# Thirteen conditioning tiles of the attention moved from VectorE to GpSimd and ScalarE, with a reordered first stage and tree-shaped score maxima

## The chip, the cores and the metric

The kernel runs as one program on all 8 cores of one Trainium2 chip. Each core works on its own 132 of the 1056 tokens and nothing is exchanged between cores. The metric is the device time of the slowest core in microseconds. PE is TensorE (PEld its weight load), DVE is VectorE, ACT is ScalarE, POOL is GpSimd, SP is SyncE, which issues the DMAs here.

## The reference, cut to what matters

One layer of a streaming encoder for 1024 prompt frames and 32 frames of a running stream, in float32:

```python
mod = jax.nn.silu(c) @ w_ada + b_ada                       # (1024) @ (1024, 6144), once per stream
sh1, sc1, g1, sh2, sc2, g2 = jnp.split(mod[:, None, :], 6, axis=-1)
h = rms_norm(x, norm_mix_g) * (1 + sc1) + sh1
proj = h @ w_in                                            # c_q 768, c_kv 256, k_r 32, u, g_b, g_c 512 each
q = rms_norm(c_q, q_norm_g) @ w_uq                         # 8 heads of 64 + 32 (rotary)
kv = rms_norm(c_kv, kv_norm_g) @ w_ukv                     # 8 heads, keys 64 and values 64
p = softmax((q_nope @ k_nope + q_rope @ k_rope) * SM_SCALE, masked by chunk)
mix = concat(p @ v, g_b * conv(g_c * u)) @ w_out
x = x + g1 * mix
h = rms_norm(x, norm_ffn_g) * (1 + sc2) + sh2
x = x + g2 * ((silu(h @ w_gate) * (h @ w_up)) @ w_down)
y = rms_norm(x, final_norm_g)
```

## The kernel before, in words

**Stages.** Each core holds up to 1024 token slots (`XK`, 8 slabs of 128 features) and computes latents and keys for all of them, queries and the rest for its own 132. The order is: first stage (the `sc1` gains, then the latent and key projection `kv_product`, eight steps k over the slabs); the own tokens' latent columns; eighteen more panels of `w_in` with latent norm and convolution; values; the queries; eight heads; output projection; gate and up (44 panels); down (22 panels); final norm.

**Conditioning tiles.** `w_ada` comes in 48 tiles of 128x1024. The first 8 ("gain") are products on PE (`first_gain`, L526). The other 40 ("ada") are dot products with `COND`, the silu of the two conditioning vectors, spread over the partitions: `ada()` on DVE does a tile with two SCALAR_TENSOR_TENSOR of 128x1024 with an accumulated sum (L1151), one per stream. Before, all 40 are on DVE: 8 in the first stage (`EARLY_JUNK`), 2 among the panels, 4 behind the values, 3 between the rotations of the queries, 11 in the heads (one per head, two in heads 1, 3 and 6), 4 in the output projection, 8 in gate and up. The program also holds another way for a tile, used by none before: GpSimd writes the product of tile and vector into `PROD[st]` (L1523), ScalarE sums it with an accumulating copy (`add_ada`), and GpSimd may write `PROD[st]` again only after that sum (`ada_added`). There is one `PROD` buffer per stream, and both lie over `HI1` and `HI2`, the rounded weights of the first stage.

**First stage.** For each slab k, ACT writes a rounded copy scaled by the gain (`slot_hi`, L913), DVE the rest (`slot_lo`, L1188), PE multiplies with three weight panels, 18 products per k (L575 to L577), into a ring of three `XH`. ACT squares each slab and DVE adds the squares (L1196); their sums on PE (L593) give the token norms, which PE spreads (L558) before step k = 7. Gains of slabs 4 to 7 need the gain tiles 4 to 7.

**Heads.** Three engines loop over the heads h. PE: scores of 6 key tiles, the spread of the maxima of h-1 (L742), 2 more key tiles, values of h-2 (L756), keys of a later pair (L704 to L706), `turn_maxima(h)` (L734). ACT: three copies of the scores to `SS` (L1067), the exponential of h-1 (L1072), two copies of keys (L1059). DVE: `shift(h-1)` (L1412), `maxima(h)` (L1400, a reduction of 128x1056 to 128x132), `divide(h-2)` (L1422, L1424), `top_maxima(h)` (L1406), then the tiles of the head. `turn_maxima(h)` waits for `maxima(h)`, and PE runs its list in order, so the scores of h+1 wait for it.

**Order of transfers.** SP issues all loads in one written list (`load_order`); weight and conditioning tiles go round a ring of 12 buffers `RAW`, and a load waits until the tile 12 places before it has been used.

## Time and profile before

| | us |
|---|---|
| median of 3 runs | 383.76 (382.93 to 409.74) |
| profiled execution, its own time | 382.38 |
| its span on the slowest core (core 6) | 380.6 |
| cores in that execution | 375.9 to 380.6 |
| PE busy, PEld busy, DVE busy | 326.9, 297.6, 217.8 |
| ACT busy, POOL busy | 109.7, 6.9 |
| HBM read | 85.70 MB, 227 GB/s over the span |

Starts are in us from the span's start. In a timeline row the bracket tells how long the engine had been idle ahead of it and what released it. A float32 product of PE has two records, so "x12" is six products.

### The profile page before, as it was taken

The page shows a single profiled execution, that of the slowest core. Times are in us where ns is not written, and L with a number is a line of the kernel's source. Part 1 is how long each engine was busy: PE and PEld are TensorE (multiplying, and loading weights), DVE is VectorE, ACT ScalarE, POOL GpSimd, SP SyncE. Part 2 cuts the span into 40 slices and gives each one's busy share as a digit, 9 for nine tenths or more (in the row PEclk, how much of TensorE's full clock was granted, in tenths as well). Part 3 has the DMA queues.
Part 4 walks back from the last instruction along what each step waited for, and adds up shares of the span by engine and source line. Part 5 has one row for each costly group of instructions (what it writes and reads, how often), then busy time and mean ns, then how long its engine had stood idle before and what let it go on. Part 6 is the DMA issues. An engine that isn't in the chain of part 4 may idle for free.

```text
span 380.6 us, 6728 instructions; the slowest of 8 cores (375.9 to 380.6 us)
## 1 busy us (share of the span) xinstructions
PE 326.9 (86%) x2320; PEld 297.6 (78%) x2320; DVE 217.8 (57%) x415; ACT 109.7 (29%) x229; POOL 6.9 (2%) x13
## 2 busy tenths in 40 slices
PE   1969899779999996785969778799999999999991
PEld 0254688679998886774959677688999999999991
DVE  0164398955796769999897986935533540111012
ACT  1181543354321662353434211263000000000002
POOL 0000000000100000000000000000000000001010
PEclk9969989968999999997867969999999999999998
DMA  6999999534569827953221332997999999999701
GB/s 169 321 338 328 341 300 346 155 103 146 174 230 301 310 75 247 344 175 107 76 95 53 108 105 69 282 324 224 316 289 341 340 340 327 292 347 337 291 2 57
DMA packets 24704, 86.84 MB, mean 228 GB/s; under 512 B 2904, under 2 KB 3480, under 8 KB 24544
## 3 DMA queue, kind: packets, MB, share of 16 engines
q1 hardware_dynamic: 24672, 86.41, 69.4%
q8 instruction: 20, 0.33, 0.4%
q14 instruction: 12, 0.10, 0.1%
HBM read 85.70 MB, written 0.70 MB: 227 GB/s over the span
## 4 chain that ended last, share of the span: by engine, by line
PE 59%; DVE 21%; issue 12%; ACT 4%; DMA 2%; DVEq 1%; SPq 0%; ACTq 0%
PE PS L547 25%; PE PS L858 10%; DVE JUNK L1151 5%; PE PS L526 4%; PE PS L756 3%; DVE MP L1400 3%; DVE EARLY_JUNK L1151 2%; PE PS L721 2%; DVE SQS L1196 2%; DMA RAW<-w_ada 2%; PE PS L575 1%; PE PS L636 1%; PE PS L577 1%; PE PS L576 1%; DVE SS L1412 1%
## 5 line engine op out<-in xcount | busy, mean ns | idle before, releaser
L1151 DVE SCALAR_TENSOR_TENSOR JUNK<-RAW,COND 128x1024 f32<-128x1024 f32 x64 | 78.2, 1223 | 4.6 <-DVE MOD L1161 0.2
L547 PE MATMUL PS<-H,RAW 128*128 128x132 f32 x640 | 72.7, 276 | 0.5 <-ACT H L1113 0.3
L547 PEld LDWEIGHTS PS<-H,RAW 128*128 128x128 f32 x640 | 72.2, 190 | 1.0 <-issue 1.0
L858 PE MATMUL PS<-AB,RAW 128*128 128x132 f32 x352 | 40.6, 276 | 0.0
L858 PEld LDWEIGHTS PS<-AB,RAW 128*128 128x128 f32 x352 | 40.1, 190 | 0.0
L547 PE MATMUL PS<-HO,RAW 128*128 128x134 f32 (+1 forms) x288 | 36.1, 285 | 1.1 <-DVE MIX L1345 0.6
L547 PEld LDWEIGHTS PS<-HO,RAW 128*128 128x128 f32 x288 | 35.2, 197 | 1.6 <-issue 1.6
L1497 DVE TENSOR_TENSOR AB<-PS,SL 128x132 f32<-128x132 f32 x20 | 5.9, 296 | 44.8 <-PE PS L547 44.8
L1445 DVE SCALAR_TENSOR_TENSOR XN<-PS,MOD,X 128x32 f32<-128x32 f32 (+1 forms) x16 | 3.8, 281 | 36.9 <-PE PS L858 36.9
L575 PE MATMUL PS<-XH,HI 128*128 128x446 f32 x48 | 19.6, 409 | 5.7 <-DVE XH L1188 5.5
L1119 ACT ACTIVATE SL<-PS 128x132 f32<-128x132 f32 x20 | 5.6, 281 | 63.6 <-PE PS L547 63.6
L526 PE MATMUL PS<-RAW,CS 128*2 128x512 f32 x32 | 16.4, 667 | 8.0 <-DMA RAW<-w_ada 8.0
L721 PE MATMUL PS<-QT,KT 100*128 100x132 f32 x128 | 22.0, 322 | 1.3 <-ACT KT L1059 1.1
L721 PEld LDWEIGHTS PS<-QT,KT 100*128 100x128 f32 x128 | 19.1, 225 | 2.8 <-issue 2.8
L756 PE MATMUL PS<-SS,VV 128*128 128x132 f32 x128 | 20.5, 327 | 0.0
L1151 DVE SCALAR_TENSOR_TENSOR EARLY_JUNK<-RAW,COND 128x1024 f32<-128x1024 f32 x16 | 19.6, 1224 | 0.9
L756 PEld LDWEIGHTS PS<-SS,VV 128*128 128x128 f32 x128 | 19.9, 240 | 0.0
L577 PE MATMUL PS<-XH,KVL 128*128 128x446 f32 x48 | 18.8, 392 | 0.0
L576 PE MATMUL PS<-XH,HI 128*128 128x446 f32 x48 | 18.8, 392 | 0.0
L526 PEld LDWEIGHTS PS<-RAW,CS 128*2 128x2 f32 x32 | 2.7, 91 | 19.5 <-issue 19.5
L768 PE MATMUL PS<-MIX,RAW 128*128 128x132 f32 x128 | 16.7, 284 | 0.3 <-DVE MIX L1424 0.3
L575 PEld LDWEIGHTS PS<-XH,HI 128*128 128x128 f32 x48 | 10.0, 208 | 8.8 <-issue 8.0
(157 smaller groups left out, 440.3 us busy)
## 6 DMA issues: line engine op xcount, KB each, us to landing
RAW<-w_ada SPq DMA_DIRECT2D x48, 512.0 KB, 8.9
RAW<-w_gu SPq DMA_DIRECT2D x44, 512.0 KB, 11.4
RAW<-w_down SPq DMA_DIRECT2D x22, 512.0 KB, 15.0
RAW<-w_in SPq DMA_DIRECT2D x18, 512.0 KB, 4.7
XK<-x_slots SPq DMA_DIRECT2D x8, 512.0 KB, 20.0
RAW<-w_out SPq DMA_DIRECT2D x8, 512.0 KB, 3.2
RAW<-w_uq SPq DMA_DIRECT2D x8, 384.0 KB, 6.4
RAWK<-w_in SPq DMA_DIRECT2D x3, 512.0 KB, 11.8
```

The lines of the kernel that those rows point to most:

```text
L526: mm = pe.matmul(PS[0:2, ROW_BANK, :], CS[:, k, :], RAW[g % NRAW][:, i * HS:(i + 1) * HS], start=k == 0, stop=k == KD - 1)
L547: mm = pe.matmul(dst, RAW[raw_of(s)][:, k * P:(k + 1) * P], t, start=k == 0, stop=k == len(tokens) - 1)
L575: pe.matmul(dst, HI[i][:, c], XH[k % RING][:, 0, xs], start=k == 0, stop=False)
L576: pe.matmul(dst, HI[i][:, c], XH[k % RING][:, 1, xs], start=False, stop=False)
L577: mm = pe.matmul(dst, KVL[i][:, c], XH[k % RING][:, 0, xs], start=False, stop=k == KD - 1)
L721: mm = pe.matmul(PS[:, 3 + t // 3, (t % 3) * W:(t % 3 + 1) * W], KT[0:QC, h % 4, t * P:(t + 1) * P], QT[0:QC, h, :], start=True, stop=True)
L756: mm = pe.matmul(PS[:, VALUE_BANKS[h % 2], 0:W], VV[:, t, h // 2, VH * (h % 2):VH * (h % 2) + 2 * VH], SS[h % 3][:, t, :], start=t == 0, s ...
L768: mm = pe.matmul(PS[:, bank, 0:W], RAW[raw_of(S_OUT + m)][:, k * P:(k + 1) * P], MIX[:, k, :], start=k == NPAIR, stop=k == NPAIR - 1)
L858: mm = pe.matmul(PS[:, m % TILES, 0:W], RAW[raw_of(s)][:, b % 8 * P:(b % 8 + 1) * P], AB[:, k, :], start=k == 0, stop=k == NF - 1)
L1151: dve.scalar_tensor_tensor(junk_of(n)[:], RAW[g % NRAW][:], 1.0, COND[:, st, :], ALU.mult, ALU.mult, accum_out=MOD[:, tile_of(n), st:st + ...
L1196: dve.tensor_tensor(SQS[:], SQ[0][:] if k == 1 else SQS[:], SQ[k % 2][:], ALU.add).then_inc(squares_summed, 1)
L1400: dve.tensor_reduce(MP[:, h % 2, :], SS[h % 3][:].rearrange("p t q -> p q t"), AX_X, ALU.max).then_inc(max_part, 1)
```

## The change

Four things are changed together.

1. **First stage.** SP issues gain tile 0 ahead of the identity; the weight panels 1 and 2 come behind gain tile 4; the conditioning vectors `COND` come behind gain tile 6, two tiles later than before; the slabs are listed anew. PE computes gain 4 before step 0, gains 5 and 6 after step 0 and gain 7 after step 1 (before: 4 after step 0, 5 to 7 after step 1). Slab 0 is rounded in two halves, so that PE can start on the first. ACT rounds slab 3 before it keeps the second gain row, and DVE's list puts the second gains behind slab 3 and half of tile 1, and spreads tiles 1 and 2 in halves.
2. **Query stage.** Five tiles on DVE behind the values instead of four, none between the rotations instead of three.
3. **Maxima.** One reduction becomes three pairwise maxima (128x528, 128x264, 128x132), each waiting for the one before.
4. **Heads.** Thirteen tiles instead of eleven (two in heads 1, 2, 3, 4 and 6), all by way of GpSimd and ScalarE: ACT's list gets one or two `add_ada` at the end of each head, POOL's list 26 products, DVE's list none.

```diff
-ADA_FIRST, ADA_PANELS, ADA_VALUES, ADA_UQ, ADA_OUT, ADA_LAST = KD, 2, 4, 3, 4, KD
-ADA_HEAD = (1, 3, 6)
+ADA_FIRST, ADA_PANELS, ADA_VALUES, ADA_OUT, ADA_LAST = KD, 2, 5, 4, KD
+ADA_HEAD = (1, 2, 3, 4, 6)
 GAIN_AFTER = ADA_OUT + 1
 AHEAD = 2
 Y_PARTS = ((0, 5), (5, KD))
 N_ADA = 5 * KD
-FROM_HEADS = ADA_FIRST + ADA_PANELS + ADA_VALUES + ADA_UQ
...
-    return [], pooled + alone
+    return sorted(pooled + alone), []
...
-    order = [("gain", n) for n in range(HALF_KD + 1)] + [("ada", next(ada))] + [("gain", n) for n in range(HALF_KD + 1, KD)]
+    order = [("gain", n) for n in range(KD - 1)] + [("ada", next(ada)), ("gain", KD - 1)]
...
-        if h < ADA_VALUES + ADA_UQ - 1:
+        if h < ADA_VALUES - 1:
...
-WEIGHTS_AFTER = {("gain", HALF_KD - 1): range(N_KV)}
-SLOTS_AFTER = {("gain", 3): (1,), ("gain", 4): (2,), ("gain", 7): (3,), ("ada", 1): (4, 5), ("ada", 2): (6, 7)}
+WEIGHTS_AFTER = {("gain", 3): (0,), ("gain", 4): (1, 2)}
+SLOTS_AFTER = {("gain", 3): (0,), ("gain", 4): (1,), ("gain", 6): (2,), ("gain", 7): (3,), ("ada", 1): (4, 5), ("ada", 2): (6, 7)}
...
+        MT = at("MT", [P, 4, W], F32, hhl0 + 28800)
...
-            sp.dma_start(IDENT[:], d_ident).then_inc(ident_loaded, 16)
...
+                if (kind, n) == ("gain", 0):
+                    sp.dma_start(IDENT[:], d_ident).then_inc(ident_loaded, 16)
...
-                    if i == 0:
-                        sp.dma_start(XK[:, 0], d_x[:, 0]).then_inc(x_loaded[0], 16)
-                if (kind, n) == ("gain", HALF_KD):
+                if (kind, n) == ("gain", 6):
...
+            first_gain(4)
             for k in range(KD):
                 kv_product(k)
-                for n in {0: (4,), 1: (5, 6, 7)}.get(k, ()):
+                for n in {0: (5, 6), 1: (7,)}.get(k, ()):
                     first_gain(n)
...
-                pe.wait_ge(x_lo, k + 1)
+                pe.wait_ge(x_lo, k + 2 if k else 1)
...
-                act.activation(XH[k % RING][:, 0, :], XK[:, k, W:NS], ACT.Copy, scale=A1[:, k, 1:2]).then_inc(x_hi, 1)
+                for a, b in ((0, HN), (HN, NO)) if k == 0 else ((0, NO),):
+                    act.activation(XH[k % RING][:, 0, a:b], XK[:, k, W + a:W + b], ACT.Copy, scale=A1[:, k, 1:2]).then_inc(x_hi, 1)
...
             slot_hi(2)
             square_slots(2)
+            slot_hi(3)
             keep_row(1)
-            slot_hi(3)
             square_slots(3)
...
+                for _ in range(1 + (h in ADA_HEAD)):
+                    add_ada()
...
-                dve.wait_ge(x_hi, k + 1)
                 dve.wait_ge(gain_ready, k // HALF_KD + 1)
-                dve.scalar_tensor_tensor(XH[k % RING][:, 1, :], XK[:, k, W:NS], A1[:, k, 1:2], XH[k % RING][:, 0, :].bitcast(F32),
-                                         ALU.mult, ALU.subtract).then_inc(x_lo, 1)
+                for n, (a, b) in enumerate(((0, HN), (HN, NO)) if k == 0 else ((0, NO),)):
+                    dve.wait_ge(x_hi, k + 2 if k else n + 1)
+                    dve.scalar_tensor_tensor(XH[k % RING][:, 1, a:b], XK[:, k, W + a:W + b], A1[:, k, 1:2],
+                                             XH[k % RING][:, 0, a:b].bitcast(F32), ALU.mult, ALU.subtract).then_inc(x_lo, 1)
...
             slot_lo(2)
             ada()
             add_squares(2)
-            first_gain(1)
             slot_lo(3)
             add_squares(3)
-            ada()
+            half_ada()
+            first_gain(1)
             add_squares(4)
             slot_lo(4)
+            half_ada()
             add_squares(5)
             slot_lo(5)
-            ada()
+            half_ada()
             add_squares(6)
             slot_lo(6)
+            half_ada()
             add_squares(7)
             ada()
...
                 rotate_query(h)
-                if h < ADA_UQ:
-                    ada()
...
-                dve.tensor_reduce(MP[:, h % 2, :], SS[h % 3][:].rearrange("p t q -> p q t"), AX_X, ALU.max).then_inc(max_part, 1)
+                dve.tensor_tensor(MT[:], SS[h % 3][:, 0:4, :], SS[h % 3][:, 4:8, :], ALU.max).then_inc(max_step, 1)
+                dve.wait_ge(max_step, 2 * h + 1)
+                dve.tensor_tensor(MT[:, 0:2, :], MT[:, 0:2, :], MT[:, 2:4, :], ALU.max).then_inc(max_step, 1)
+                dve.wait_ge(max_step, 2 * h + 2)
+                dve.tensor_tensor(MP[:, h % 2, :], MT[:, 0, :], MT[:, 1, :], ALU.max).then_inc(max_part, 1)
...
-                for _ in range(1 + (h in ADA_HEAD) if h < HEADS else 0):
-                    ada()
```

SP, the first transfers. `RAW_43` to `RAW_54` are the ring's twelve buffers, `RAWK` the weight panels of the first stage. Before:

```order
L466 DMA VEC<-vectors 128x185
L467 DMA IDENT<-ident 128x128
L490 DMA RAW_43<-w_ada 128x1024
...
L492 DMA RAWK_138<-w_in 128x1024
L494 DMA XK<-x_slots 128x1024
L492 DMA RAWK_139<-w_in 128x1024
L492 DMA RAWK_140<-w_in 128x1024
L498 DMA XK<-x_slots 128x1024
L490 DMA RAW_47<-w_ada 128x1024
L496 DMA COND<-cond 128x2048
```

With the change, from the weight panel on:

```order
L496 DMA RAWK_138<-w_in 128x1024
L500 DMA XK<-x_slots 128x1024
L492 DMA RAW_47<-w_ada 128x1024
L496 DMA RAWK_139<-w_in 128x1024
L496 DMA RAWK_140<-w_in 128x1024
L500 DMA XK<-x_slots 128x1024
L492 DMA RAW_48<-w_ada 128x1024
L492 DMA RAW_49<-w_ada 128x1024
L498 DMA COND<-cond 128x2048
```

Gain tile 4 (`RAW_47`) moved ahead of two weight panels, and `COND` now has gain tiles 5 and 6 ahead of it.

ACT, heads 2 and 3: copies of the scores, exponential of the head before, copies of keys. Before:

```order
L1067 ACTIVATE SS_104<-PS 128x396 x2
L1067 ACTIVATE SS_104<-PS 128x264
L1072 ACTIVATE SS_146<-SS_146 128x1056
L1059 ACTIVATE KT<-PS 64x512 x2
L1067 ACTIVATE SS_145<-PS 128x396 x2
```

With the change, the same stretch:

```order
L1073 ACTIVATE SS_104<-PS 128x396 x2
L1073 ACTIVATE SS_104<-PS 128x264
L1078 ACTIVATE SS_146<-SS_146 128x1056
L1065 ACTIVATE KT<-PS 64x512 x2
L899 ACTIVATE PROD_59,MOD<-PROD_59 128x1024
L899 ACTIVATE PROD_60,MOD<-PROD_60 128x1024
L899 ACTIVATE PROD_59,MOD<-PROD_59 128x1024
L899 ACTIVATE PROD_60,MOD<-PROD_60 128x1024
```

Four sums now stand between the keys of a head and the scores of the next, which follow them on ACT.

DVE, heads 6 and 7, from the second last maxima. Before:

```order
L1406 TENSOR_REDUCE MXC<-PS 66x2
L1151 SCALAR_TENSOR_TENSOR JUNK,MOD<-RAW_44,COND 128x1024 x2
L1151 SCALAR_TENSOR_TENSOR JUNK,MOD<-RAW_45,COND 128x1024 x2
L1412 TENSOR_TENSOR SS_145<-SS_145,PS 128x1056
L1400 TENSOR_REDUCE MP<-SS_146 128x132
```

With the change:

```order
L1423 TENSOR_REDUCE MXC<-PS 66x2
L1429 TENSOR_TENSOR SS_145<-SS_145,PS 128x1056
L1413 TENSOR_TENSOR MT<-SS_146 128x528
L1415 TENSOR_TENSOR MT<-MT 128x264
L1417 TENSOR_TENSOR MP<-MT 128x132
```

The tiles left DVE, and the maxima are three operations with two inputs in SBUF instead of one with one.

## Rows read from the trace of the kernel before

**Rows 1.** chain that ended last, whole kernel (page, part 4): share by engine

```profile
PE 59%; DVE 21%; issue 12%; ACT 4%; DMA 2%; DVEq 1%; SPq 0%; ACTq 0%
```

**Rows 2.** timeline, PE, first 68 us: start, duration, what, [idle before <- releaser]

```profile
33.58 5.31 PE L526 MATMUL PS<-RAW,CS 128*2 128x512 f32 x12
45.61 0.44 PE L575 MATMUL PS<-XH,HI 128*128 128x446 f32 x1 [1.86 <-DVE XH L1188]
67.17 0.44 PE L575 MATMUL PS<-XH,HI 128*128 128x446 f32 x1
```

**Rows 3.** timeline, ACT and DVE, 26 to 59 us

```profile
26.05 1.92 ACT L929 ACTIVATE COND<-COND 128x2048 f32<-128x2048 f32 x1 [0.54 <-DMA COND<-cond]
29.06 1.15 DVE L1188 SCALAR_TENSOR_TENSOR XH<-XK,A,XH 128x892 fp32r<-128x892 f32 x1 [2.22 <-ACT XH L913]
43.85 0.17 DVE L1178 TENSOR_TENSOR MOD<-PS,VEC 128x8 f32<-128x8 f32 x1 [10.02 <-PE PS L537]
58.07 1.22 DVE L1196 TENSOR_TENSOR SQS<-SQS,SQ 128x1024 f32<-128x1024 f32 x1
```

**Rows 4.** by stretch: us, busy PE, PEld, DVE, ACT, POOL; PEclk, DMA share, GB/s

```profile
22.00:46.00 24.00, 21.75 (x80) 13.99 (x81) 11.37 (x15) 11.75 (x12) 0.00 (x0) 0.91 1.00 340
194.60:204.70 10.10, 10.10 (x44) 9.48 (x45) 8.25 (x11) 2.55 (x5) 0.00 (x0) 0.55 0.16 52
204.70:211.60 6.90, 5.59 (x47) 5.24 (x46) 6.28 (x9) 3.67 (x6) 0.00 (x0) 1.00 0.24 78
```

**Rows 5.** timeline, PE and DVE, query stage

```profile
137.99 1.23 DVE L1151 SCALAR_TENSOR_TENSOR JUNK<-RAW,COND 128x1024 f32<-128x1024 f32 x1
140.06 4.21 PE L547 MATMUL PS<-CN,RAW 128*128 128x132 f32 x36
141.68 0.29 DVE L1384 TENSOR_TENSOR QR<-PS,TRIG 32x132 f32<-32x132 f32 x1 [2.46 <-PE PS L547]
147.70 1.97 PE L721 MATMUL PS<-QT,KT 100*128 100x132 f32 x16
153.94 2.06 DVE L1400 TENSOR_REDUCE MP<-SS 128x132 f32<-128x1056 f32 x1
```

**Rows 6.** timeline, PE, attention heads 1 and 7

```profile
164.67 0.38 PE L734 MATMUL PS<-IDENT,MP 128*66 128x128 f32 x2 [0.62 <-DVE MP L1400]
221.59 0.61 PE L734 MATMUL PS<-IDENT,MP 128*66 128x128 f32 x2 [4.35 <-DVE MP L1400]
229.64 1.96 PE L756 MATMUL PS<-SS,VV 128*128 128x132 f32 x16
```

**Rows 7.** by line, DVE: shapes, count | busy, mean ns | idle before

```profile
L1151 DVE SCALAR_TENSOR_TENSOR JUNK<-RAW,COND 128x1024 f32<-128x1024 f32 x64 | 78.2, 1223 | 4.6 <-DVE MOD L1161 0.2
L1400 DVE TENSOR_REDUCE MP<-SS 128x132 f32<-128x1056 f32 x8 | 16.2, 2028 | 0.6 <-ACT SS L1067 0.6
L1289 DVE TENSOR_TENSOR SQL<-SQL 128x446 f32<-128x446 f32 x2 | 1.2, 624 | 1.7 <-ACT SQL L973 1.6
L1497 DVE TENSOR_TENSOR AB<-PS,SL 128x132 f32<-128x132 f32 x20 | 5.9, 296 | 44.8 <-PE PS L547 44.8
```

**Rows 8.** by line, ACT

```profile
L918 ACT ACTIVATE HI<-RAWK 128x1024 fp32r<-128x1024 f32 x3 | 3.0, 1046 | 9.0 <-DMA RAWK<-w_in 9.0
L1067 ACT ACTIVATE SS<-PS 128x396 f32<-128x396 f32 (+1 forms) x24 | 11.0, 464 | 15.9 <-PE PS L721 15.7
L1072 ACT ACTIVATE SS<-SS 128x1056 f32<-128x1056 f32 x8 | 8.7, 1084 | 21.2 <-DVE SS L1412 21.2
L1059 ACT ACTIVATE KT<-PS 64x512 f32<-64x512 f32 x16 | 9.4, 590 | 8.8 <-PE PS L706 8.5
```

**Rows 9.** timeline, POOL and a DVE row beside it

```profile
101.94 1.81 POOL L1516 MEMSET VV<- 128x2048 f32 x1 [101.26 <-DVE CKV L1305]
102.87 1.22 DVE L1151 SCALAR_TENSOR_TENSOR JUNK<-RAW,COND 128x1024 f32<-128x1024 f32 x1
337.15 0.62 POOL L1527 TENSOR_SCALAR H<-XN,VEC 128x132 f32<-128x132 f32 x1 [233.40 <-DVE XN L1445]
```

26 lines of the change are left out of this document (16 added, 10 removed).

## The prediction

> **What bounds it now.** I read the chain that ended last first: PE holds 59% of it, DVE 21%, waiting between instructions 12% [rows 1]. So DVE's share can be won only where PE waits for it. The timeline shows three such places.
>
> In the first stage PE reaches step 3 at 45.61 after waiting for DVE [rows 2]. DVE itself sat idle for 10.02 us until 43.85 [rows 3], because the second gains need gain tiles 5 to 7, which PE takes in one piece of 5.31 us (1.77 each) [rows 2]. From there DVE's list (squares, rounding rests, tiles) sets the pace up to step 7 at 67.17 [rows 2].
>
> In the query stage DVE waits 2.46 us for the first query, then puts a tile between the rotations, and the first maxima start only at 153.94 [rows 5].
>
> In the heads PE waits for the maxima: 4.35 us ahead of head 7's turn [rows 6], with DVE busy 8.25 of 10.10 us in one head and 6.28 of 6.90 in the next [rows 4]. After such a wait PE runs at a granted clock of 0.55, that is mostly at 1.2 GHz, for a head: 10.10 us of busy time where the head after it, at 1.00 (2.4 GHz), has 5.59 [rows 4]. ACT is busy 2.55 and 3.67 us there, POOL not at all.
>
> **The change, part by part,** against the profiled execution's 382.38 us (span 380.6; the median of the runs is 383.76, 0.4% above it).
>
> *First stage.* COND lands two tiles later. A tile is 524 KB, at 340 GB/s [rows 4] 1.54 us, so its silu starts at 26.05 + 3.1 = 29.1 [rows 3], ends at 31.1, slab 2 is rounded by 32.1 (1.0, as the 1.05 of 128x1024 in rows 8 for fewer columns), and DVE starts its rest at 32.2 instead of 29.06 [rows 3]. What comes earlier in the change (the identity, the half of slab 0, gain 4 in PE's idle time) only gives PE room ahead of that. From 32.2 DVE has up to the last sum of squares: five rests of 1.1, six sums of 1.15, six halves of a tile at 1.34 (1.22 plus the accumulator and the wait), gains 0.5: 5.5 + 6.9 + 8.0 + 0.5 = 20.9, so it ends at 53.1. Before it ended at 58.07 + 1.22 = 59.3 [rows 3]. The 10 us of idle time are gone because the second gains now need one gain tile behind step 1 and stand behind work that needs none. That is 6.2; PE has steps 1 to 5 done by then within a microsecond, so I take **-6.0**. The order behind it (reciprocal, tile, rest of slab 7, tiles, own columns) is the same, and PE and DVE pass the shift on. Bounds: 0 (loads late) and -8.
>
> *Query stage,* told in the times of before. The fifth tile (2.7 us) fills the 2.46 us wait: +0.2. Three tiles of 2.68 between the rotations go: DVE could be 8.0 earlier. Then PE is late: three queries take 4.21, so 1.4 each, a head's scores 1.97 [rows 5]. Queries 2 and 3 follow their banks at 142.7 and 144.2, the scores run 145.7 to 147.7, the copies end at 148.2, and the maxima start at 148.3 instead of 153.94. Up to the turn of head 1, PE has in a row: queries 4 and 5, keys, head 1's scores, queries 6 and 7, keys; that ends at 159.4 instead of 164.67 [rows 6]: **-5.3**. One tile's sums are on ACT in between and cost nothing there: ACT ends the copies of head 1 at 157.1.
>
> *Maxima.* 128x446 take 0.624, 128x132 0.296 [rows 7], so 1.04 ns per column: 528 take 0.71, 264 take 0.43, 132 take 0.30; with two waits for a semaphore, 0.17 each, a head's maxima take 1.78 instead of 2.03. Where ACT sets the pace, this is hidden.
>
> *Heads.* DVE loses 11 tiles, ACT gets 26 sums, POOL 26 products. Two prices are in no row. A sum: a copy of 128x1024 is 1.05 [rows 8], DVE's tile 1.34 with its accumulator; bounds 1.05 and 1.34, I take 1.25. A product: POOL's one write of 2048 columns took 1.81, 0.88 ns a column, so 0.9 us for 1024 is the lower end; 128x132 took 0.62 [rows 9], in proportion 4.8 us for 1024, the upper end. 0.62 less 132 x 0.88 ns leaves 0.5 fixed; two inputs at 0.9 each on top make 2.3. I take 2.4, near the middle and nearest to the 2048-column row, which is the one of this length.
>
> In a head with two tiles ACT sums both buffers, and POOL can fill the first again only after its sum: sum, product, product, sum, with the other two sums beside the products. That is 2 x 1.25 + 2 x 2.4 + 0.4 for semaphores = 7.7 us in which ACT stands, ahead of the next head's copies. ACT's head is then 1.3 (three copies, 0.464 mean, overlapping) + 1.0 (exponential, 1.084) + 1.2 (two copies of keys, 0.590 each) [rows 8] + 7.7 = 11.2. PE's work of a head is 6.9 at the full clock [rows 4], so **ACT waiting for POOL sets the pace** in heads 1 to 4 and 6.
>
> The sums of head 1 start at 161.8 (keys at 159.4, an exponential with its table, copies of keys), head 2's copies end at 170.9, then three heads of 11.2: 204.5. Head 5 has one tile: 6.0 on ACT, but PE's way from the maxima through turn, scores and copies is 7.7 after a pause: 212.2. Head 6 has no keys: 1.0 + 7.7 + 1.3 = 10.0: 222.2. Maxima and turn of head 7: 224.3. From the turn of head 1 that is 64.9 us instead of 221.59 - 164.67 = 56.9 [rows 6]: **+8.0**. From there to the last values (229.64 [rows 6], 8.05 us) nothing changes: before, DVE's tile there was hidden behind PE.
>
> *Behind it* the lists are the same; the last head tile's buffer is free at about 222, well before its panel is needed.
>
> **Sum:** 382.38 - 6.0 - 5.3 + 8.0 = **379.1 us**. A tenth of a microsecond in the product is 5 x 2 x 0.1 = 1.0 in the time, and so is a tenth in the sum. At the product's lower end PE's 6.9 a head takes over and the heads gain 10: 361; at the upper end it is 379.1 + 24 = 403. The Trainium skill, GPSIMD Engine Reference, section Elementwise (side-by-side cycle accounting), measured 4497 ns for a product of 2048 columns; half of it, an estimate, is 2.25, and the sum would be 377.6.
>
> **Rivals.**
>
> *Turn-taking (slower).* Maxima, rotations and DVE's tiles read two inputs in SBUF, as POOL's products do. If one must wait for the other, the three steps of the maxima can each meet a product. Where ACT waits 7.7 us a head, up to some 5 us of that are covered. Not covered: the first tile's two products against the five tiles behind the values (4.8), and the last maxima, which start while a product of the next tile runs (3 x 2.4 = 7.2): 379.1 + 12.0 = 391.1; if heads 0 and 5 pay as well, 397. It decides from the point where head 7's maxima take over 4 us. For it: nothing in the trace; against it: a DVE tile took 1.22 beside POOL's fill [rows 9], but that reads nothing. By this rule the Trainium skill, SBUF — State Buffer, section Who interferes with whom, speaks against this change: a VectorE instruction with two SBUF inputs and a GpSimd one that reads SBUF exclude each other for a whole instruction. No run shown here has such a pair.
>
> *Fast products.* At 1.6 us a head with two tiles costs ACT 9.6 and the sum is 379.1 - 8.0 = 371.1. For it: 0.88 ns a column in one row. Against it: 0.5 fixed and two inputs.
>
> *Slow products.* At 3.2, +8: 387.1. For it: the 132-column row in proportion.
>
> *First stage not passed on.* Weight panels 1 and 2 and COND are later in the list; if they or the slabs hold up DVE by 3 to 4 us, the time is 382.5.
>
> **How the numbers follow.** Forecast 0.44 (375 to 383.5 by a product of 2.1 to 2.7 and a sum of 1.1 to 1.34), turn-taking 0.26, fast 0.14, slow 0.08, first stage 0.08. The range 371 to 394 leaves out half of the fast case and a third of turn-taking. A difference of 2% of 383.76 (7.7 us) is about what can be told from none: faster means below 376.1, which is the fast case, a fifth of the forecast's and little else, 0.25; slower means above 391.4: half of turn-taking and the tail of slow products with it, 0.22; within 0.53.
>
> **What would show it.** Step 7 of the first stage near 61 instead of 67.17; the turn of head 1 near 153.5 (159.4 less 6.0); ACT's sums in heads 1 to 4 spread over about 7.7 us, with waits for POOL between them; turns 11 us apart; POOL products of 2.3 to 2.5. Wrong are: products away from 2.4, maxima with gaps between their three steps or DVE rows longer than in rows 7 (turn-taking), a first stage whose DVE still idles for COND, or a PE granted the lower clock in more heads than before.

## The result

The changed kernel took 392.87 us (median of 4 runs, 392.1 to 394.17) against 383.35 us for the kernel before: a ratio of 1.026, 95% interval 1.0235 to 1.0286, **slower**. In a later set on another chip it was 1.035 (1.032 to 1.039). The forecast was 379.1 us, 1.2% faster than before. The time lies in its range, but in the turn-taking rival (391.1), which had a chance of 0.26; a slower kernel had 0.22. In some executions a part of the chip runs disturbed; every ratio leaves these runs out, and a kernel that met them often has a median that says less than its ratio.

The page of the profiled execution (392.1 us, span 390.2 on core 2), parts 2, 4 and 5. In part 5 the columns are count | busy us, mean ns | idle before, and what ended it:

```profile
POOL 0000000000100410779938660000000000001110
PEclk9998998889999979979587598899999999999998
PE 51%; issue 15%; DVE 15%; ACT 6%; DMA 6%; SPq 2%; POOL 2%; DVEq 1%; ACTq 0%; POOLq 0%
L1538 POOL TENSOR_TENSOR PROD<-RAW,COND 128x1024 f32<-128x1024 f32 x26 | 62.8, 2445 | 69.1 <-ACT PROD L899 35.3
L1158 DVE SCALAR_TENSOR_TENSOR JUNK<-RAW,COND 128x1024 f32<-128x1024 f32 x38 | 50.4, 1326 | 2.8 <-DVE MOD L1173 0.2
L899 ACT ACTIVATE PROD<-PROD 128x1024 f32<-128x1024 f32 x26 | 27.3, 1050 | 14.7 <-POOL PROD L1538 14.7
L1413 DVE TENSOR_TENSOR MT<-SS 128x528 f32<-128x528 f32 x8 | 13.8, 1728 | 17.9 <-ACT SS L1073 17.9
L739 PE MATMUL PS<-IDENT,MP 128*66 128x128 f32 x16 | 3.5, 306 | 23.8 <-DVE MP L1417 23.8
```

PE's share of the chain fell from 59% to 51%, DVE's from 21% to 15% [rows 1], and POOL has only 2%: a reader who looks for POOL as the bound does not find it. Two rows give it away. PE waits 23.8 us for the maxima ahead of its turns, where it waited 13.3 us before, and the first step of those maxima, 128x528, takes 1728 ns in the mean. By the row of 128x446 (0.624) [rows 7] it should take 0.71. DVE's tile is longer too, 1326 instead of 1223 ns [rows 7].

The timeline of DVE and POOL shows which ones. First behind the values, then the maxima of heads 1 and 3, with the products beside them:

```profile
131.73 1.23 DVE L1158 SCALAR_TENSOR_TENSOR JUNK<-RAW,COND 128x1024 f32<-128x1024 f32 x1
133.06 3.23 DVE L1158 SCALAR_TENSOR_TENSOR JUNK<-RAW,COND 128x1024 f32<-128x1024 f32 x1
136.40 3.18 DVE L1158 SCALAR_TENSOR_TENSOR JUNK<-RAW,COND 128x1024 f32<-128x1024 f32 x1
139.69 1.23 DVE L1158 SCALAR_TENSOR_TENSOR JUNK<-RAW,COND 128x1024 f32<-128x1024 f32 x1
...
132.42 6.08 POOL L1538 TENSOR_TENSOR PROD<-RAW,COND 128x1024 f32<-128x1024 f32 x2 [33.81 <-DMA RAW<-w_ada]
...
155.48 1.25 DVE L1429 TENSOR_TENSOR SS<-SS,PS 128x1056 f32<-128x1056 f32 x1 [1.25 <-PE PS L747]
158.23 0.73 DVE L1413 TENSOR_TENSOR MT<-SS 128x528 f32<-128x528 f32 x1 [1.50 <-ACT SS L1073]
159.07 2.41 DVE L1415 TENSOR_TENSOR MT<-MT 128x264 f32<-128x264 f32 x1
163.82 2.30 DVE L1403 TENSOR_TENSOR QT<-QR,QR 32x132 f32<-32x132 f32 x1 [0.17 <-DVE QR L1400]
...
183.09 2.58 DVE L1413 TENSOR_TENSOR MT<-SS 128x528 f32<-128x528 f32 x1 [4.54 <-ACT SS L1073]
186.14 0.43 DVE L1415 TENSOR_TENSOR MT<-MT 128x264 f32<-128x264 f32 x1 [0.47 <-DVE MT L1413]
186.68 2.25 DVE L1417 TENSOR_TENSOR MP<-MT 128x132 f32<-128x132 f32 x1
...
156.04 5.15 POOL L1538 TENSOR_TENSOR PROD<-RAW,COND 128x1024 f32<-128x1024 f32 x2 [17.54 <-ACT PROD L899]
163.63 9.37 POOL L1538 TENSOR_TENSOR PROD<-RAW,COND 128x1024 f32<-128x1024 f32 x4 [2.44 <-ACT PROD L899]
```

Every long DVE row but one adds about 2 us, whatever its size (264 columns 2.41, 132 columns 2.25, 32x132 2.30), and all of them have two operands in SBUF. The exception (195.16, 528 columns in 1.18) began 0.6 us before the end of a product. The subtraction of the maxima has one in PSUM, and it stays at 1.25 beside a product (155.48). POOL waits too: two products take 4.7 us alone and 6.08 and 5.15 where a DVE row lies ahead of one. Over the trace DVE's rows are 18 us longer than free: 8.1 at the first step, 2.0 each at the second, the third and the rotations, 4.0 at two value-stage tiles. Not every row that could meet a product is blocked, since the engine that comes second only waits for the instruction in progress.

TensorE then pays a second time, most of all in the queries. Here is PE's timeline between the values and the scores with the turn of head 5, and then the view by stretch (columns as in rows 4) for the queries and from the turn of head 2 to that of head 6:

```profile
141.84 5.62 PE L550 MATMUL PS<-CN,RAW 128*128 128x132 f32 x24 [4.05 <-DVE QR L1400]
...
213.30 0.61 PE L739 MATMUL PS<-IDENT,MP 128*66 128x128 f32 x2 [7.89 <-DVE MP L1417]
```

```profile
141.80:147.30 5.50, 5.46 (x25) 5.50 (x26) 2.00 (x7) 0.27 (x1) 0.00 (x0) 0.50 0.65 258
...
174.80:189.20 14.40, 6.02 (x45) 5.22 (x46) 8.10 (x8) 9.79 (x19) 12.38 (x6) 0.85 0.28 96
189.20:199.50 10.30, 10.30 (x44) 9.55 (x45) 5.89 (x9) 4.33 (x8) 6.57 (x3) 0.54 0.32 104
199.50:213.30 13.80, 5.91 (x46) 5.24 (x44) 5.20 (x7) 10.65 (x19) 9.67 (x5) 0.84 0.15 53
213.30:223.00 9.70, 9.70 (x46) 9.40 (x47) 5.04 (x8) 4.74 (x10) 6.05 (x3) 0.52 0.26 90
```

After PE's pause of 4.05 us the granted clock is 0.50 (1.2 GHz), and 24 matmuls take 5.62 us instead of the 2.87 they take later at 2.4 GHz. In the heads a long stretch (14.40 and 13.80 us, PE busy 6), which ends in a wait for the maxima (8.32 and 7.89 us), is followed by a head at 0.54 or 0.52, in which PE is busy all the time for the same work. But before, the trace had two such heads as well, the one of rows 4 at 0.55 and this one, behind waits of 3.14 and 4.17 us:

```profile
175.70:185.00 9.30, 9.17 (x44) 8.68 (x45) 8.03 (x10) 2.58 (x5) 0.00 (x0) 0.63 0.17 57
```

Between the turns of heads 1 and 7 PE is busy for 45.9 us instead of 43.6 (medians over the cores). So in the heads the low clock costs about 2 us more than before; the rest of their loss is waiting.

### The profile page after: what moved, and what is told of

The parts are those of the page before. It is cut to its first block, busy times and chain, and to the rows that moved or that the text cites. A ratio compares the mean times of both kernels' runs of the same rounds, so it can differ in the third digit from the quotient of the medians.

```text
span 390.2 us, 6850 instructions; the slowest of 8 cores (384.6 to 390.2 us)
## 1 busy us (share of the span) xinstructions
PE 330.6 (85%) x2320; PEld 300.5 (77%) x2320; DVE 200.9 (51%) x380; ACT 136.7 (35%) x282; POOL 69.7 (18%) x39
## 3 DMA queue, kind: packets, MB, share of 16 engines
q1 hardware_dynamic: 24672, 86.41, 66.8%
## 4 chain that ended last, share of the span: by engine, by line
PE 51%; issue 15%; DVE 15%; ACT 6%; DMA 6%; SPq 2%; POOL 2%; DVEq 1%; ACTq 0%; POOLq 0%
PE PS L550 25%; PE PS L863 10%; DMA RAW<-w_ada 6%; PE PS L761 4%; PE PS L726 3%; DVE MT L1413 2%; DVE JUNK L1158 2%; DVE EARLY_JUNK L1158 2%; POOL PROD L1538 2%; ACT SS L1073 1%; SPq L492 1%; DVE MT L1415 1%; ACT XA L1104 1%; PE PS L641 1%; ACT PROD L899 1%
## 5 line engine op out<-in xcount | busy, mean ns | idle before, releaser
L1538 POOL TENSOR_TENSOR PROD<-RAW,COND 128x1024 f32<-128x1024 f32 x26 | 62.8, 2445 | 69.1 <-ACT PROD L899 35.3
L1158 DVE SCALAR_TENSOR_TENSOR JUNK<-RAW,COND 128x1024 f32<-128x1024 f32 x38 | 50.4, 1326 | 2.8 <-DVE MOD L1173 0.2
L899 ACT ACTIVATE PROD<-PROD 128x1024 f32<-128x1024 f32 x26 | 27.3, 1050 | 14.7 <-POOL PROD L1538 14.7
L1542 POOL TENSOR_SCALAR H<-XN,VEC 128x132 f32<-128x132 f32 x8 | 4.9, 615 | 147.5 <-DVE XN L1460 147.5
L1127 ACT ACTIVATE SL<-PS 128x132 f32<-128x132 f32 x20 | 5.6, 282 | 63.5 <-PE PS L550 63.5
L528 PE MATMUL PS<-RAW,CS 128*2 128x512 f32 x32 | 17.9, 712 | 9.2 <-DMA RAW<-w_ada 9.1
L739 PE MATMUL PS<-IDENT,MP 128*66 128x128 f32 x16 | 3.5, 306 | 23.8 <-DVE MP L1417 23.8
L1413 DVE TENSOR_TENSOR MT<-SS 128x528 f32<-128x528 f32 x8 | 13.8, 1728 | 17.9 <-ACT SS L1073 17.9
L761 PE MATMUL PS<-SS,VV 128*128 128x132 f32 x128 | 22.3, 347 | 0.0
L761 PEld LDWEIGHTS PS<-SS,VV 128*128 128x128 f32 x128 | 21.5, 258 | 0.3 <-issue 0.2
L739 PEld LDWEIGHTS PS<-IDENT,MP 128*66 128x66 f32 x16 | 1.5, 120 | 25.8 <-issue 25.5
```

Of the source, the lines that this page charges most:

```text
L528: mm = pe.matmul(PS[0:2, ROW_BANK, :], CS[:, k, :], RAW[g % NRAW][:, i * HS:(i + 1) * HS], start=k == 0, stop=k == KD - 1)
L739: mm = pe.transpose(PS[0:W // 2, SUMS, n * P:(n + 1) * P], MP[:, h % 2, n * W // 2:(n + 1) * W // 2], IDENT[:])
L761: mm = pe.matmul(PS[:, VALUE_BANKS[h % 2], 0:W], VV[:, t, h // 2, VH * (h % 2):VH * (h % 2) + 2 * VH], SS[h % 3][:, t, :], start=t == 0, s ...
L899: act.activation(PROD[st][:], PROD[st][:], ACT.Copy, accum_out=MOD[:, tile_of(n), st:st + 1]).then_inc(ada_added, 1)
L1127: act.activation(SL[:, j % 2, :], PS[:, j % 2, 0:W], ACT.Silu).then_inc(gate_done, 1)
L1158: dve.scalar_tensor_tensor(junk_of(n)[:], RAW[g % NRAW][:], 1.0, COND[:, st, :], ALU.mult, ALU.mult, accum_out=MOD[:, tile_of(n), st:st + ...
```

## The experiments

All edits are to the changed kernel unless another is named. Beside the ratio to the kernel before, three readings are used, each a median over the eight cores: the start of PE's turn of head 0 (of its weight load), the time from there to the turn of head 7 (called *the heads*), and the end. The heads depend little on the chip's clock (65.4 us in the kernel before and in *front_only*, on chips where the kernel before took 383 and 405 us). The turn of head 0 depends on it more: one and the same kernel has it at 147.7 us (*all_on_dve*) and at 144.6 (*all_on_dve_again*). *front_only*, *all_on_dve*, *one_reduction* and *one_input* ran on the chip with 405 us, so their turn of head 0 is to be read as some 3 us too late.

### What each part of the change brings

**front_only**: the kernel before with the new first stage. **front_query**: with the new query stage too. **all_on_dve** and **all_on_dve_again**: and with the three-step maxima, so the changed kernel but for GpSimd:

```diff
-    return sorted(pooled + alone), []
+    return [], pooled + alone
...
-                for _ in range(1 + (h in ADA_HEAD)):
-                    add_ada()
...
                     top_maxima(h)
+                for _ in range(1 + (h in ADA_HEAD) if h < HEADS else 0):
+                    ada()
```

> The kernel before with the changed first stage alone (load order, halves of slab 0 and of the conditioning tiles, place of IDENT and of the slabs); value stage, query stage, reduction and the ten pooled-by-nobody tiles of the heads as before. The changed kernel began the value stage 5.1 us earlier than before and still ended 9.5 us later. Theory 1 (turn-taking of GpSimd's products with VectorE's operations on two SBUF operands is the loss, the new first stage is a gain that lasts): 383.4 - 5.1 = 378 us, up to 380 if a later load eats a part. Rival (the earlier first stage is eaten by a later wait, loads above all): 382 to 384 us. If the new first stage hurts by itself: above 386 us.

> The kernel before with the changed first stage and the changed query stage (no conditioning tile between the queries, one more in the value stage, thirteen in the heads, all on VectorE) and the maxima as one reduction: nothing on GpSimd or ScalarE. It separates the prediction's first two terms from the rest: prediction 11.3 us earlier at the turn of head 0 (6.0 + 5.3). Medians over cores so far: before 155.0, first stage alone 152.3, with query stage and three-step maxima 144.6 us. Expected 145 us for head 0 (10 us earlier), the heads 63.5 us plus 8 x 0.4 = 66.7 us (thirteen tiles on VectorE in place of ten), the time 0.975 to 0.985 of the kernel before.

> The changed kernel with one thing undone: all thirteen tiles of the heads are computed by VectorE after each head's division, GpSimd and ScalarE have none. First stage, value and query stage, and the three-step maxima stay. Theory 1 (turn-taking): every three-step maximum takes its free lengths 0.71 + 0.43 + 0.30 = 1.44 us (mean in the changed kernel 1.73 + 0.68 + 0.54 = 2.95 us), the value stage's tiles 1.23 us each; the time is 383.4 - 5.1 (first stage) - 5.3 (query stage) + 3 x 2.46 (tiles more on VectorE) - 8 x 0.6 (maxima) = 375.6 us, between 371 and 379. Theory 2 (the new front, query stage or maxima are the loss, not the work on GpSimd): 388 us or more.

> The version with all thirteen tiles on VectorE (GpSimd and ScalarE have none), a second time, on the chip of this set, to be compared with the mixes. In its first trace: head 0's turn at 145 to 151 us, the heads' turns 64.7 us, 0.978 of the kernel before with all runs counted. Expected again 0.97 to 0.98; the mix with the late start should be up to 1 per cent faster if turn-taking costs it little, and slower if VectorE's half tiles meet every product.

| kernel | of the kernel before | turn of head 0 | heads |
|---|---|---|---|
| before | 1 | 155.0 | 65.4 |
| front_only | 0.989 (0.986 to 0.993) | 152.3 | 65.4 |
| front_query | no interval; two runs of 372.64 and 374.19 us beside 381.85 to 387.02 | 144.3 | 66.5 |
| all_on_dve_again | 0.969 (0.965 to 0.974) | 144.6 | 63.5 |
| changed kernel, again | 1.035 (1.032 to 1.039) | 150.9 | 79.1 |

(*all_on_dve*, on the chip with the lower clock, has no interval: medians of 396.44 and 405.46 us, 0.978.) So the first stage and the query stage together do what the forecast said (10.7 us at the turn of head 0), the three steps give 3.0 us in the heads (66.5 to 63.5), and the whole loss comes with the products on GpSimd and their sums on ScalarE: 6.3 us ahead of head 0 and 15.6 us in the heads. Theory 2 of *all_on_dve* (388 us) is out. Its theory 1 has the size right, but this pair of runs does not tell an exclusion from any other cost of the products. (The expectations count ten tiles in the heads of the kernel before; there are eleven.)

**before_three_steps**: the kernel before with the maxima in three steps.

> The kernel before with one thing changed: the maxima of a head in three steps instead of one reduction (free lengths 0.71 + 0.43 + 0.30 us and two waits of 0.1 us, 1.65 us, against 2.03 us). No product stands beside them. Prediction's step: 0.25 to 0.4 us per head on TensorE's wait for the maxima, 2 to 3 us in all, 380 us. If the step is hidden: 382.5 us. Were it slower than before, the three steps would cost by themselves.

The ratio is 0.997 (0.989 to 1.005), the heads 61.0 instead of 65.4 us. The steps had their free lengths:

```profile
L1403 DVE TENSOR_TENSOR MT<-SS 128x528 f32<-128x528 f32 x8 | 5.6, 702 | 0.3 <-ACT SS L1070 0.3
L1405 DVE TENSOR_TENSOR MT<-MT 128x264 f32<-128x264 f32 x8 | 3.5, 433 | 1.2 <-DVE MT L1403 0.5
L1407 DVE TENSOR_TENSOR MP<-MT 128x132 f32<-128x132 f32 x8 | 2.4, 296 | 0.8
```

They cost nothing by themselves. What they bring in the whole time this run leaves open, as its interval holds both no gain and the expected 3 us.

### What excludes what

**one_reduction**: the maxima as one reduction, as before.

```diff
-                dve.tensor_tensor(MT[:], SS[h % 3][:, 0:4, :], SS[h % 3][:, 4:8, :], ALU.max).then_inc(max_step, 1)
...
+                dve.tensor_reduce(MP[:, h % 2, :], SS[h % 3][:].rearrange("p t q -> p q t"), AX_X, ALU.max).then_inc(max_part, 1)
```

> The changed kernel with the maxima of a head as one reduction, as before (one SBUF operand; 2.03 us), and thirteen tiles on GpSimd and ScalarE. Theory 1 (turn-taking needs two SBUF operands on VectorE's side): the reduction keeps 2.03 us beside a product, so VectorE's maxima take 8 x 2.03 = 16.2 us instead of 8 x 2.95 = 23.6 us, and the time falls by about 7 us from 392.9 to 386 us (384 to 389); the two value-stage tiles stay at 3.2 us. Theory 2 (ScalarE's 14.7 us of waits for GpSimd set the pace of the heads, whatever VectorE does): the waits stay and the time stays within 2 us of 392.9, or rises with the longer free length. Theory 3 (GpSimd's product slows every VectorE operation): the reduction is stretched to 4 us or more, and the time is 395 us or more.

It was 0.994 of the kernel before (0.990 to 0.999). The reduction keeps its length beside products, 2.07 instead of 2.03 us [rows 7]; DVE and POOL of core 0, then the group:

```profile
171.70 2.06 DVE L1413 TENSOR_REDUCE MP<-SS 128x132 f32<-128x1056 f32 x1 [5.63 <-ACT SS L1073]
164.39 9.35 POOL L1534 TENSOR_TENSOR PROD<-RAW,COND 128x1024 f32<-128x1024 f32 x4 [2.93 <-ACT PROD L899]
```

```profile
L1413 DVE TENSOR_REDUCE MP<-SS 128x132 f32<-128x1056 f32 x8 | 16.6, 2072 | 22.7 <-ACT SS L1073 22.7
L899 ACT ACTIVATE PROD<-PROD 128x1024 f32<-128x1024 f32 x26 | 27.3, 1052 | 15.0 <-POOL PROD L1534 15.0
```

The four products from 164.39 to 173.74 cover the whole reduction, and neither is longer. The heads fell from 79.1 to 70.4 us, with ScalarE's 15.0 us of waits untouched: theory 1 holds, theory 3 falls, and theory 2 is wrong in that the waits stay and the time does not. The gain, 1.026 or 1.035 to 0.994, is 12 us or more, where theory 1 had 7.

**one_input** and **fills** change what POOL reads. In the first the tiles of the heads lack the conditioning's factor, in the second they are left out; both are there for their rows only.

```diff
-                    pool.tensor_tensor(PROD[st][:], RAW[g % NRAW][:], COND[:, st, :], ALU.mult).then_inc(ada_product, 1)
+                    pool.tensor_scalar(PROD[st][:], RAW[g % NRAW][:], 1.0, None, ALU.mult).then_inc(ada_product, 1)
```

> The changed kernel with GpSimd reading one SBUF operand instead of two: RAW times the constant 1.0 into PROD in place of RAW times COND, so the conditioning's factor is left out of the thirteen tiles of the heads. Theory 1 as the Trainium skill's page SBUF — State Buffer, section Who interferes with whom, would have it, and as the changed kernel's rows suggest (an operation of VectorE with two SBUF operands waits for GpSimd's whole instruction, whatever GpSimd computes): the three-step maxima still show single lengths near one GpSimd instruction, and the time follows that instruction's length: if it takes 1 to 1.3 us, VectorE waits half as long, 383 to 388 us. Rival (the wait comes from GpSimd's two reads at once): VectorE's maxima take 0.71, 0.43 and 0.30 us each time, the two value-stage tiles 1.23 us, and the time is 372 to 378 us.

```diff
+                    for part in range(2):
+                        pool.memset(PROD[st][:], 0.5).then_inc(fill_step, 1)
+                        pool.wait_ge(fill_step, 4 * i + 2 * st + part + 1)
-                    pool.tensor_tensor(PROD[st][:], RAW[g % NRAW][:], COND[:, st, :], ALU.mult).then_inc(ada_product, 1)
+                    pool.memset(PROD[st][:], 0.5).then_inc(ada_product, 1)
```

> The changed kernel with each product on GpSimd replaced by three fills of the product buffer with a constant (no SBUF operand is read, 2.7 us for the three by the rows of a fill of twice the size, 1.81 us), so the conditioning tiles of the heads are left out. The product with two SBUF operands kept VectorE's operations off for up to 2.1 us, the one-operand form for 0.65 us at most. If it is reading that excludes VectorE: all of VectorE's two-operand operations at their free length (0.71, 0.43, 0.30, 0.29 and 1.23 us), head 0's turn 4 us earlier, the heads at 72 to 76 us (a chain of 2.8 us per product, as the one-operand form's 73.6). If any GpSimd instruction excludes VectorE: the value-stage tiles and the maxima's steps are stretched by up to 0.9 us each, the heads above 76 us.

The value-stage tiles of *one_input* with its POOL row and the maxima of a head with theirs, then the value-stage tiles of *fills*, both core 0:

```profile
127.77 1.23 DVE L1158 SCALAR_TENSOR_TENSOR JUNK<-RAW,COND 128x1024 f32<-128x1024 f32 x1
129.11 1.86 DVE L1158 SCALAR_TENSOR_TENSOR JUNK<-RAW,COND 128x1024 f32<-128x1024 f32 x1
131.08 1.23 DVE L1158 SCALAR_TENSOR_TENSOR JUNK<-RAW,COND 128x1024 f32<-128x1024 f32 x1
132.42 1.86 DVE L1158 SCALAR_TENSOR_TENSOR JUNK<-RAW,COND 128x1024 f32<-128x1024 f32 x1
128.53 6.41 POOL L1538 TENSOR_SCALAR PROD<-RAW 128x1024 f32<-128x1024 f32 x2 [34.48 <-DMA RAW<-w_ada]
...
149.36 0.71 DVE L1413 TENSOR_TENSOR MT<-SS 128x528 f32<-128x528 f32 x1 [1.10 <-ACT SS L1073]
150.17 1.08 DVE L1415 TENSOR_TENSOR MT<-MT 128x264 f32<-128x264 f32 x1
147.17 5.53 POOL L1538 TENSOR_SCALAR PROD<-RAW 128x1024 f32<-128x1024 f32 x2 [12.23 <-ACT PROD L899]
```

```profile
129.18 1.23 DVE L1159 SCALAR_TENSOR_TENSOR JUNK<-RAW,COND 128x1024 f32<-128x1024 f32 x1
130.52 1.23 DVE L1159 SCALAR_TENSOR_TENSOR JUNK<-RAW,COND 128x1024 f32<-128x1024 f32 x1
131.85 1.23 DVE L1159 SCALAR_TENSOR_TENSOR JUNK<-RAW,COND 128x1024 f32<-128x1024 f32 x1
128.65 2.03 POOL L1540 MEMSET PROD<- 128x1024 f32 x2 [33.93 <-DMA RAW<-w_ada]
130.80 0.95 POOL L1542 MEMSET PROD<- 128x1024 f32 x1
```

Beside fills no DVE row is longer, though they cover 129 to 133 us with gaps of only 0.12 us: writing alone excludes nothing. Beside the one-operand form a DVE tile waits 0.63 us, not the form's whole length, which is 2.77 us, more than the product's 2.36. In the maxima the first step begins 2.2 us into such an instruction and keeps its 0.71 us; the second begins 0.26 us into the next and waits 0.65. So neither theory of *one_input* came out: its wait is neither a whole instruction nor nothing, and my length for it (1 to 1.3 us) was wrong by a factor of two. The Trainium skill, SBUF — State Buffer, section Who interferes with whom, says that a VectorE instruction with two SBUF inputs contends with a GpSimd instruction that reads SBUF and not with one that only writes it, and that one with at most one SBUF input, outside VectorE's two-port modes, does not contend. With that rule the rows of the product, the reduction and the fills all agree. The same page of the Trainium skill, section SBUF: two separate sides, says that whoever starts first holds the shared ports for the whole instruction. That fits the product (a wait of 2 us, 2.36 long), not the one-operand form (0.63 of 2.77).

*fills* was 1.000 of the kernel before (0.998 to 1.003); *one_input* has no interval (medians of 407.32 and 405.46 us). With fills the heads took 76.0 us at 3.04 us per buffer (2.03, 0.95 and a wait), with *one_input* 74.6 at 2.77, and head 0's turn in *fills* came at 143.4. So even without any exclusion the chain of GpSimd and ScalarE makes the heads long. The forecast had 1.0 us for each tenth in the product: on top of the 62.3 us from the turn of head 1 to that of head 7 in *reduction_late* (below), whose products take 2.37, that gives 69.0 for *fills* and 66.3 for *one_input*, an estimate; measured are 68.9 and 66.8.

### Where the loss sits: buffers, maxima, start

The yardstick of this set is the changed kernel itself:

> The changed kernel itself, word for word, on the chip that carries this set: the yardstick for the other three. Every theory expects the first-to-last turn of the heads' maxima (head 0 to head 7 on TensorE) at 79 us as in its first trace, against 65 us in the kernel before, and a ratio to the kernel before of 1.02 to 1.03.

Its heads were 79.1 us; the ratio was a little over what was expected, 1.035.

**four_buffers**: GpSimd may run two tiles ahead of ScalarE.

```diff
+        PROD += [at("PROD2", [P, D], F32, top_hi0), at("PROD3", [P, D], F32, o + 12288)]
...
-                    if i:
-                        pool.wait_ge(ada_added, 2 * i - 1 + st)
+                    if i == 1 and st == 0:
+                        pool.wait_ge(v_kept, KT_TILES)
+                    if i >= 2:
+                        pool.wait_ge(ada_added, 2 * i - 3 + st)
```

> The changed kernel with four product buffers instead of two: GpSimd may run two tiles ahead of ScalarE's sums (the second tile not before the values are kept). ScalarE waited 14.7 us for GpSimd in the changed kernel, up to 2.6 us at a time. Theory 2 (that pair's handshake sets the pace of the heads): ScalarE's waits fall below 5 us and the heads' 79 us to about 70, 8 us or more off the time. Theory 1 (turn-taking sets it): products only move to earlier places beside VectorE's operations; the waits of ScalarE fall, but VectorE's three-step maxima still average over 2.5 us (free: 1.44), the heads keep 74 to 82 us, and the time changes by -5 to +2 us.

**late_start**: the first product waits for the fourth query (not the sixth, as a half sentence of its expectation has it).

```diff
             pool.memset(VV[:, :, :, VH:2 * VH], 1.0).then_inc(v_ones, 1)
+            pool.wait_ge(q_ready, HEADS - UQ_LATE)
```

> The changed kernel, but GpSimd begins its first product only when six rotated queries' first part is in place (it waits for the fourth query), so that no product stands beside the value stage's tiles. Theory 1 (turn-taking): both value-stage tiles that took 3.23 and 3.18 us take 1.23 us, TensorE's 4.05 us pause ahead of the queries goes, with it the queries' 5.62 us for two at the low clock (2.87 us at the high one); head 0 turns 4.0 to 6.7 us earlier; the heads' 79 us stay or grow by up to 4 us, since the first tile is no longer computed ahead: 2 to 6 us less than the changed kernel. Theory 2 (the pace of the GpSimd and ScalarE pair alone decides, from the first product to the last sum): a product chain that starts later ends later, the time is 0 to 6 us more.

The groups of *four_buffers* (core 4), and TensorE's queries in *late_start* (core 7):

```profile
L902 ACT ACTIVATE PROD<-PROD 128x1024 f32<-128x1024 f32 x26 | 27.1, 1047 | 1.4 <-POOL PROD L1543 1.4
L1418 DVE TENSOR_TENSOR MT<-MT 128x264 f32<-128x264 f32 x8 | 15.0, 1874 | 1.2 <-DVE MT L1416 0.5
```

```profile
136.04 5.88 PE L550 MATMUL PS<-CN,RAW 128*128 128x132 f32 x48
```

*four_buffers* is the run that changed my mind. ScalarE's waits went (14.7 to 1.4 us), the maxima got longer still (0.94, 1.87 and 1.03 us in the mean, 3.84 in sum instead of 2.95), and yet the heads fell to 71.5 us. Its own theory 1 expected 74 to 82, theory 2 about 70. So the handshake (GpSimd may write a buffer again only when ScalarE has summed it) is a second part of the loss. In *late_start* the queries run as one piece at the high clock (48 matmuls in 5.88 us, 24 took 5.62), head 0's turn comes 5 us earlier (145.9), and the heads give back 2.3 (81.4), as theory 1 had it.

The pairs and all three together:

> Of the three remedies, four buffers and the one reduction; the first product as early as in the changed kernel. If the remedies in the heads act together and the late start acts on the value stage alone: head 0's turn at 150 to 154 us (two value-stage tiles at 3.2 us), the heads 59 to 63 us, about 371 to 373 us, 0.97 to 0.975 of the kernel before. If the late start is what brought the heads from 70 to 61.3 us: heads 68 us or more and 0.99.

> Of the three remedies, the one reduction and the late start, with two product buffers. If the two-buffer handshake is a part of the loss of its own: the heads' turns about 70 us (69.5 with the reduction alone), head 0's turn at 146 us: 0.98 to 0.99 of the kernel before. If without VectorE's stretched steps the handshake costs nothing: 61 to 64 us and 0.96.

> Of the three remedies, four buffers and the late start, with the maxima in three steps. If turn-taking at the maxima is a part of its own: the heads' turns 71 us (71.4 with four buffers alone), head 0's turn at 146 us: 0.98 to 0.99 of the kernel before. If with four buffers the stretched steps lie beside other work: 61 to 64 us and 0.96.

> All thirteen tiles on GpSimd and ScalarE as in the changed kernel, with the three remedies together: four product buffers, the maxima as one reduction (one SBUF operand) and the first product after the fourth query. Measured apart, from the turn of head 0 to that of head 7: changed kernel 79.3 us, four buffers 71.4, one reduction 70 (before: 65.4), and the late start moved head 0's turn from 152 to 148 us. If turn-taking and the two-buffer handshake are two parts of one loss and both must go: 62 to 67 us, head 0 at 146 to 148 us, so 0.965 to 0.985 of the kernel before. If they are the same loss told twice (either remedy takes away all there is): 70 us again, 0.99 to 1.00 of the kernel before.

| first product | buffers | maxima | turn of head 0 | heads | of the kernel before |
|---|---|---|---|---|---|
| early | 2 | three steps | 150.9 | 79.1 | 1.035 (1.032 to 1.039) |
| early | 4 | three steps | 149.8 | 71.5 | 1.009 (1.004 to 1.014) |
| early | 2 | reduction | 153.4 | 70.4 | 0.994 (0.990 to 0.999) |
| early | 4 | reduction | 150.6 | 60.1 | 0.962 (0.952 to 0.972) |
| late | 2 | three steps | 145.9 | 81.4 | 1.025 (1.017 to 1.033) |
| late | 4 | three steps | 148.4 | 79.4 | no interval; two runs of 388.08 and 390.25 us beside 382.14 to 385.74 |
| late | 2 | reduction | 145.3 | 69.8 | 0.974 (0.964 to 0.985) |
| late | 4 | reduction | 146.9 | 61.3 | 0.959 (0.954 to 0.963) |

With the early start the two remedies add up: 8 to 10 us for the buffers, 9 to 11 for the reduction, 19 together. So the loss has two causes in series, the exclusion at the maxima and the two-buffer handshake, and not one told twice. With the late start four buffers help only where the maxima are a reduction (8.5 us against 2.0). There the exclusion is the larger part, 18 us: in *four_late* on core 0 all three steps of a head were seen blocked or pushed back (0.99, 2.40 and 2.26 us at 170.78), and neither theory of that run (71 us, or 61 to 64) had its 79.4. The late start moves head 0's turn by 4 to 5 us (8.1 in the rows with the reduction and two buffers, of which some 3 are the chip of *one_reduction*), but by 1.4 us with four buffers and three steps, where it also costs 7.9 us in the heads.

*four_one_late* has the lowest time of the case: **366.84 us, 0.959 of the kernel before**; *four_reduction* (0.952 to 0.972) cannot be told from it. Its stretches on core 2 say what bounds it now:

```profile
167.80:175.70 7.90, 6.05 (x45) 5.26 (x46) 4.92 (x6) 7.85 (x16) 7.90 (x5) 1.00 0.30 104
175.70:185.10 9.40, 6.05 (x44) 5.24 (x45) 4.98 (x6) 7.55 (x15) 9.40 (x5) 1.00 0.37 115
194.20:201.60 7.40, 5.87 (x48) 5.30 (x47) 5.03 (x6) 6.95 (x13) 7.40 (x4) 1.00 0.43 144
```

From 161.13 us to its last product POOL is busy without a gap (7.90 of 7.90, 9.40 of 9.40): now it is the products themselves. Ahead of that POOL has a gap of 4.20 us, in a head in which ACT is busy 10.26 of 10.70 us.

**four_values**: four buffers, reduction, and the first product when the values are kept.

> Four buffers and the one reduction, and GpSimd's first product when the values are kept (the last value tile's copy), between the early start (head 0 at 150.6, heads 60.1 us) and the one behind the fourth query (146.9 and 61.3 us). If only the value stage's tiles were in the way: head 0 at 145 to 147 us and 60 us for the heads, 0.95 to 0.96 of the kernel before. If products beside the queries hold up the rotations (two SBUF operands of 32 x 132, 0.29 us free) and so the queries: 148 us or more and no gain.

0.968 (0.957 to 0.979), head 0 at 149.7, heads 59.7 us: no better. It does not decide its question, since the copies of the values end before DVE's last value-stage tiles, and two of these were still blocked (mean 1325 ns). Whether products beside the queries alone cost anything stays open.

### A mix

**split_reduction**: one tile per head on GpSimd, five on VectorE, the reduction. **split_late**: with the late start.

```diff
-    return sorted(pooled + alone), []
+    return pooled, alone
...
-                for _ in range(1 + (h in ADA_HEAD)):
-                    add_ada()
+                add_ada()
...
+                if h in ADA_HEAD:
+                    ada()
```

> One tile per head on GpSimd and ScalarE (eight), the five others on VectorE behind the divisions of heads 1, 2, 3, 4 and 6, and the maxima as one reduction with one SBUF operand, which a product did not stretch (2.07 us). Theory 1: only the ten half tiles on VectorE (two SBUF operands, 1.23 us) can meet a product; at most one each, 2 us, half of them: 10 us of VectorE's time, of which little lies on TensorE's path. Compared with the kernel before: five tiles instead of ten on VectorE (-12.3 us of its time), first and query stage as in the changed kernel. Forecast 0.955 to 0.975 of the kernel before, faster than all thirteen on VectorE (0.978). Theory 2 (GpSimd with ScalarE sets the pace): one tile per head is 4.7 us of products against a head's 9 us, so no wait there either; same number. If it comes out at 0.985 or more, VectorE's half tiles meet products more often than that and the turn-taking also spoils the mix.

> One tile per head on GpSimd and ScalarE and five on VectorE with the reduction, as in the run before of that name, and GpSimd's first product not before the fourth query. In the run without the wait core 0 had head 0's turn at 150.8 us, 63.5 us for the heads' turns and 156.4 us behind them; two value-stage tiles and five of VectorE's half tiles took 3.2 instead of 1.2 us. Turn-taking theory: the two of the value stage go, the turn of head 0 comes 4 to 5 us earlier, the heads keep 62 to 65 us: 0.96 to 0.975 of the kernel before, about 4 us below the version without the wait. Rival (the later products come into the heads and give it back): no change against that version.

*split_late* was 0.970 (0.964 to 0.976), with heads of 63.3 us; *split_reduction* has no interval (one run of 375.99 us beside a median of 382.07, 0.984), head 0's turn 6.4 us later (150.7) and the same heads, 63.5. That is the gain from the start, and my 0.955 to 0.975 for the version without it was too good. DVE's half tiles read RAW and COND in SBUF, and in *split_reduction* one of them is stretched to 3.2 us in each of heads 1 to 4. The mix is no better than all thirteen tiles on VectorE (0.969).

## Why the prediction was wrong

Step by step, on the profiled executions (predicted 379.1, measured 392.1, 13.0 more). The turn of head 1 was predicted at 153.5 and came at 162.14 (8.6 late), head 7's another 5.3 us late (70.2 instead of 64.9 us behind it), and what follows is 1.1 us shorter than before; 8.6 + 5.3 - 1.1 = 12.8. Of the 8.6, 6.6 lie ahead of head 0's turn; the blocked second step of head 1's maxima (2.41 instead of 0.43 us at 159.07) is 2.0 more.

```profile
162.14 0.38 PE L739 MATMUL PS<-IDENT,MP 128*66 128x128 f32 x2 [2.17 <-DVE MP L1417]
...
232.31 0.38 PE L739 MATMUL PS<-IDENT,MP 128*66 128x128 f32 x2 [3.90 <-DVE MP L1417]
```

*First stage, -6.0.* Right within two microseconds: DVE's last rest ends at 61.4 instead of 66.7 us (medians, -5.3; -4.2 in *front_only*), and 0.989 in *front_only* is about 4 us of 383. The silu of COND started at 28.97 (predicted 29.1), the rest of slab 2 at 32.15 (32.2). Part of what is missing is a load that I did not follow: slab 3's copy on ScalarE waits for its DMA until 37.10, and the last sum of squares ends at 55.5, not 53.1. The rival of a shift that is not passed on did not happen.

```profile
37.10 1.04 ACT L919 ACTIVATE XH<-XK,A 128x892 fp32r<-128x892 f32 x1 [4.11 <-DMA XK<-x_slots]
54.28 1.22 DVE L1209 TENSOR_TENSOR SQS<-SQS,SQ 128x1024 f32<-128x1024 f32 x1
```

*Query stage, -5.3.* Right as a mechanism: first and query stage together brought head 0's turn 10.7 us forward in *front_query* (predicted 11.3). In the changed kernel only 4.1 of it were left, because two value-stage tiles were stretched by 4.0 us and the first queries ran at the low clock for it (2.75 us). *fills*, without exclusion, had 11.6.

*Maxima, 1.78 us.* 0.71, 0.43 and 0.30 us were right to the hundredth where no product stands beside them; the wait between steps is 0.1, not 0.17.

*Heads, +8.0.* Both unknown prices were good: a product 2.36 (taken 2.4), a sum 1.05 + 0.19 us, of which the second is hidden in part (taken 1.25). The pace that follows, without exclusion at the maxima, is 62.3 us from the turn of head 1 to that of head 7 (*reduction_late*), where I had 64.9, so this term was 2.6 too high.

**The step that failed** is the overlap of POOL's products with DVE's work, which the sum took to be free: a term put at nothing. The runs showed some 2 us for each two-operand row of DVE that meets a product, 18 us over the trace, and with *one_reduction*, which takes away only the part at the maxima, 8.7 us of the heads. I named the exclusion as a rival, with its place and a price of 12.0 us, and gave it 0.26. That this came out within 1 us of the 13.0 is partly luck, as the places show below. The row I set against it, a DVE tile of 1.22 us beside a fill [rows 9], says nothing on it, as I wrote myself: a fill reads nothing, and *fills* showed that such a row is 1.23 us also where the product would have made it 3.2. With no row for the case, no cost was one end of a range, and I took it for the likeliest value. The other side had more places to act: the three steps, the rotations' sum and the value-stage tiles all have two operands in SBUF, and POOL was to be busy for 62 us (26 products of 2.4) in a stretch of 90.

Its places were partly wrong too. I put 7.2 us on head 7, three steps each blocked; there one step was (2.73 us), and the rest came from heads 1 to 5 and from TensorE's low clock after its pauses (2.75 us in the queries, about 2 in the heads), which the rival did not count. The heads' term that it was added to was 2.6 us too high. I also expected ScalarE's stand to cover the stretched maxima. With the early start the two causes add instead. How they add no run shows; I read it so that later maxima make later copies and sums, and these free the product buffers later.

## What to carry to other kernels

Before moving work to GpSimd, list VectorE's operations in that stretch with two SBUF operands; each can wait for the product in progress, some 2 us for 128x1024, however small it is. Where one of them is on TensorE's path, give it a form with one SBUF operand (a reduction, an operand in PSUM), though it is longer when alone: 2.03 instead of 1.65 us here was worth 9 to 18 us. And a helper engine that hands over through two buffers needs buffers for a whole burst, here four, before its own rate is the bound.

## What the runs showed of the hardware that I had not expected

- The one-operand product (tensor_scalar, 128x1024, f32) on GpSimd takes 2.77 us, more than the two-operand one (2.36), and holds off VectorE for 0.88 us at most, mostly 0.65, and only near its own start: no row that began 1.5 us or more into it was held.
- A held row begins when the product is all but over. On all cores of the changed kernel every two-operand row that began inside a product was longer by what was left of the product less 0.13 to 0.16 us (2.01 us with 2.14 left, 0.47 with 0.61 left).
- The exclusion works both ways: a product that starts inside a VectorE row takes up to 3.33 instead of 2.34 us.
- Fills on GpSimd and VectorE's two-operand rows overlap completely, at 0.95 and 1.23 us each.
- ScalarE's sum costs 0.19 us more for the accumulator, but two in a row start 1.04 us apart.
- Behind its longest waits for the maxima TensorE ran a whole head, or most of it, at the lower clock: behind 8.32 and 7.89 us at 0.54 and 0.52 in the changed kernel, behind 4.17 and 3.14 us at 0.63 and 0.55 in the one before, behind 3.14 us at 0.62 in *four_one_late*. Behind 4.05 us the queries ran at 0.50. So a late VectorE row can be paid twice.
